# Output projection, expert bias and routing order ahead of an expert loop

### What does this kernel compute?

```python
lat_mix = jnp.concatenate([gqa_attention(...), diff_attention(...)], axis=-1)   # diff part: rms_norm per head
x = x + gt1 * (lat_mix @ w_o[l])
x = x + gt2 * moe_ffn(modulate(rms_norm(x, g_ffn[l]), sh2, sc2), w_router[l], ...)

def moe_ffn(h, w_router, b_router, w_in, b_in, w_out, b_out):     # 32 experts, 4 of them for each token
    logits = (xt @ w_router + b_router).astype(jnp.float32)
    top_val, top_idx = lax.top_k(logits, TOP_K)
    gates = jax.nn.softmax(top_val, axis=-1)
    ...                                                            # tokens sorted into blocks by expert
    def expert_block(args):
        xb, e = args
        hcat = xb @ w_in[e] + b_in[e]
        x_glu = jnp.minimum(hcat[:, :D_FF], SWIGLU_LIMIT)
        x_lin = jnp.clip(hcat[:, D_FF:], -SWIGLU_LIMIT, SWIGLU_LIMIT)
        act = x_glu * jax.nn.sigmoid(SWIGLU_ALPHA * x_glu) * (x_lin + 1)
        return act @ w_out[e] + b_out[e]
    ...                                                            # gated sum over a token's experts
```

### Which lines change?

The tiles of the output projection with odd numbers no longer begin ahead of `mix_ready`; each runs whole behind it. The bias matmuls go through the turning PSUM banks ahead of the first gather, and VectorE copies them and fills `y_slot` and `g_slot` ahead of the selection. ScalarE copies the transposed tokens ahead of the Exp. The router's weights lie in another part of SBUF and are loaded once x is complete (`x_ready`). In the expert loop the transposes of the hidden rows and of the gates become matmuls with the identity.

```diff
--- before.py
+++ after.py
@@ -249,7 +249,7 @@
     slab("wo0", 2)
     slab("wo1", 2)
     chunk(("norm", 2), ("router", 0), ("htok", 0), ("htok", 1), ("htok", 2), ("htok", 3), ("pos", 0),
-          ("gates", 0))
+          ("gates", 0), *(("bout", i) for i in range(4)))
     before_loop = len(slabs)
     chunk(("norm", 3))
     for s in range(2):
@@ -434,7 +434,7 @@
         cum = cut((BLOCKS - 1) * E)
         jobs_f = cut(MAX_JOBS + 3)
         jobs = cut(MAX_JOBS + 3).bitcast(I32)
-        w_rt = arena[:, ARENA - KD * E:].rearrange("p (a b) -> p a b", b=E)
+        w_rt = cut(KD, E)
         b_out_sb = cut(D)
         logits = cut(TT, E)
         top = cut(TT, 8)
@@ -446,7 +446,6 @@
         gate = cut(TT, E)
         slot_of = cut(TT, E)
         gates_t = cut(T)
-        assert cut.at <= ARENA - KD * E
         count = tiny[:, 400:432]
         gate_sum = tiny[:, 434:438]
 
@@ -572,8 +571,6 @@
         slots_ready = sem("slots_ready")
         y_init = sem("y_init")
         over_ready = sem("over_ready")
-        bout_ready = sem("bout_ready")
-        bout_read = sem("bout_read")
 
         pos_ready = sem("pos_ready")
         angle_ready = sem("angle_ready")
@@ -1104,26 +1101,27 @@
                     begin(key)
                 for k in range(k0, k1):
                     ins = nc.tensor.matmul(half(key, m % 2), wo[n][:, k, m * P:m * P + P], mix[:, k, :],
-                                           start=(k == 0 and m % 2 == 0), stop=(k == KD - 1 and m % 2 == 1))
+                                           start=(k == 0), stop=(k == KD - 1))
                 if k1 == KD and m % 2:
                     end(ins)
 
             arrived("wo0")
             for i in range(4):
                 copied(pe, ("oa", i))
-            for m in range(4):
+            for m in (0, 2):
                 wo_tile(0, m, 0, 4)
             for i in range(2):
                 pe.wait_ge(qk_square, 3 + i)
                 nc.tensor.matmul(psum[:, 4 + i, :], con("ones"), flat(sq[:, 2 * i:2 * i + 2, :]),
                                  start=True, stop=True).then_inc(onorm_ready, 1)
             arrived("wo1")
-            for m in range(4):
+            for m in (0, 2):
                 wo_tile(1, m, 0, 4)
             pe.wait_ge(mix_ready, 1)
             for n in range(2):
-                for m in range(4):
+                for m in (0, 2):
                     wo_tile(n, m, 4, KD)
+                    wo_tile(n, m + 1, 0, KD)
 
 
             norm(2)
@@ -1159,8 +1157,17 @@
                                        con("ident"), start=True, stop=True)
             end(ins)
             for c in range(4):
-                copied(pe, ("htok", c))
-            copied(pe, ("pos", 0))
+                begin(("bout", c))
+                if c == 0:
+                    pe.wait_ge(bout_in, 16)
+                    copied(pe, ("gates", 0))
+                for m in range(2):
+                    k = 2 * c + m
+                    ins = nc.tensor.matmul(half(("bout", c), m), b_out_sb[0:E, k * P:k * P + P],
+                                           gates_t[0:E, :], start=True, stop=True)
+                end(ins)
+            for c in range(4):
+                copied(pe, ("bout", c))
 
             def gather(s, halves, n):
 
@@ -1225,11 +1232,9 @@
                     pe.wait_ge(s.x_free[c % 2], i * 4 + (c // 2 + 1))
                     for m in range(4):
 
-                        out, of = psum[:, 6 + c % 2, m * P:m * P + width], h_cat[:, c, m * P:m * P + P]
-                        if halves == 2:
-                            ins = nc.tensor.transpose(out, of, con("ident"))
-                        else:
-                            ins = nc.tensor.matmul(out, of, con("fold"), start=True, stop=True)
+                        ins = nc.tensor.matmul(psum[:, 6 + c % 2, m * P:m * P + width],
+                                               h_cat[:, c, m * P:m * P + P],
+                                               con("ident" if halves == 2 else "fold"), start=True, stop=True)
                     ins.then_inc(s.x_ready, 1)
 
                 pe.wait_ge(s.x_copied, i * 2 + 2)
@@ -1242,7 +1247,8 @@
                 pe.wait_ge(s.y_copied, i * 2 + 2)
                 scatter(s, 4, i * 4 + 3)
                 for t in range(TT):
-                    ins = nc.tensor.transpose(psum[:, 2, t * P:t * P + P], gsel[:, t, :], con("ident"))
+                    ins = nc.tensor.matmul(psum[:, 2, t * P:t * P + P], gsel[:, t, :],
+                                           con("ident"), start=True, stop=True)
                 ins.then_inc(s.gates_turned, 1)
                 pe.wait_ge(s.act_ready, i + 1)
                 down(4)
@@ -1254,13 +1260,6 @@
                 scatter(s, 0, n * 4 + 1)
 
             gather(moe, 2, 1)
-            pe.wait_ge(bout_in, 16)
-            copied(pe, ("gates", 0))
-            for k in range(KD):
-                ins = nc.tensor.matmul(psum[:, 4 + k // 2, T * (k % 2):T * (k % 2) + T],
-                                       b_out_sb[0:E, k * P:k * P + P], gates_t[0:E, :], start=True, stop=True)
-                if k % 2:
-                    ins.then_inc(bout_ready, 1)
             with pe.Fori(0, PAIRS) as i:
                 def full(j):
                     n = SLABS_1 + j
@@ -1654,10 +1653,10 @@
 
             norm(2)
             apply(2)
+            for c in range(4):
+                copy(("htok", c), h_tok[:, c // 2, BANK * (c % 2):BANK * (c % 2) + BANK])
             act.wait_ge(top_ready, 1)
             nc.scalar.activation(top_e[:, :, 0:TOP_K], top_e[:, :, 0:TOP_K], ACT.Exp).then_inc(top_exp, 1)
-            for c in range(4):
-                copy(("htok", c), h_tok[:, c // 2, BANK * (c % 2):BANK * (c % 2) + BANK])
             read_ready(act, ("gates", 0))
             read_done(nc.scalar.activation(gates_t[0:E, :], bank(("gates", 0))[0:E, 0:T], ACT.Copy), ("gates", 0))
 
@@ -2102,6 +2101,13 @@
             ins = V.tensor_scalar(slot_of, slot_of, -1.0, None, ALU.add)
             read_done(ins, key)
             copied(dve, key)
+            for c in range(4):
+                key = ("bout", c)
+                read_ready(dve, key)
+                read_done(V.tensor_copy(y_moe[:, 2 * c:2 * c + 2, :], two(bank(key))), key)
+            for c in range(4):
+                copied(dve, ("bout", c))
+
             def one(e):
                 return slice(e, e + 1) if isinstance(e, int) else bass.ds(e, 1)
 
@@ -2186,17 +2192,13 @@
                     dve.wait_ge(dve_step, own.n)
                     dve.sem_inc(x_moe, 1)
 
-            select(moe, 2, (0, 1), 0)
             own.link(V.memset(y_slot, 0.0))
             own.link(V.memset(g_slot, 0.0))
             for c in range(2):
+                dve.sem_inc(moe.x_free[c], 1)
+            for c in range(2):
                 dve.sem_inc(moe.y_copied, 1)
-            for c in range(4):
-                dve.wait_ge(bout_ready, c + 1)
-                V.tensor_copy(y_moe[:, 2 * c:2 * c + 2, :], two(psum[:, 4 + c, :])).then_inc(bout_read, 1)
-            dve.wait_ge(bout_read, 4)
-            for c in range(2):
-                dve.sem_inc(moe.x_free[c], 1)
+            select(moe, 2, (0, 1), 0)
 
 
             for b in range(1, BLOCKS):
@@ -2545,9 +2547,8 @@
             own = Steps(pool, pool_step)
             G = nc.gpsimd
 
-            pool.wait_ge(q_ready, 1)
+            pool.wait_ge(x_ready, 1)
             pool.dma_start(w_rt, w_router.rearrange("(k p) n -> p k n", p=P)).then_inc(router_in, 16)
-            pool.wait_ge(x_ready, 1)
             pool.dma_start(b_out_sb[0:E, :], b_out).then_inc(bout_in, 16)
 
             pool.wait_ge(x_ready, 2)
```

### Where does the old version spend its time?

One profiled execution on the slowest core, in us unless ns is written; L12 is line 12 of the kernel. 1 busy time (PEld: TensorE's weight loads), 2 busy tenths in 40 slices (PEclk: granted clock), 3 DMA queues, 4 the chain that ended last, 5 costly groups with the idle time before them and its releaser, 6 DMA issues.

```text
span 2236.5 us, 24737 instructions
## 1 busy us (share of the span) xinstructions
PE 2058.4 (92%) x10100; PEld 1304.5 (58%) x10100; DVE 547.1 (24%) x1168; ACT 401.1 (18%) x743; POOL 174.5 (8%) x225
## 2 busy tenths in 40 slices
PE   6999998989898888888898989999999999989998
PEld 4644653334333333333333467677888888878887
DVE  1055332222212222111122252123102404510321
ACT  3124221111111111111111120111103224320211
POOL 0000000000000000000000000000191961000000
PEclk8999989999999999999999999999999999999999
DMA  9539949999999999999999964468044343534320
GB/s 362 191 128 387 353 166 418 407 418 418 417 417 417 418 417 417 418 418 418 418 418 418 413 255 151 150 234 341 9 151 150 116 156 122 192 124 155 124 107 19
DMA packets 164372, 627.79 MB, mean 281 GB/s; under 512 B 5232, under 2 KB 9456, under 8 KB 127824
## 3 DMA queue, kind: packets, MB, share of 16 engines
q1 hardware_dynamic: 163840, 625.39, 71.4%
q0 software_dynamic: 464, 1.44, 0.2%
HBM read 625.76 MB, written 1.05 MB: 280 GB/s over the span
## 4 chain that ended last, share of the span: by engine, by line
PE 74%; DMA 15%; DVE 6%; issue 2%; ACT 2%; SPq 1%; DVEq 0%; ACTq 0%
PE psum L921 31%; PE psum L1208 22%; DMA ring<-in_w_in_dram 14%; PE psum L932 2%; PE psum L1184 2%; PE psum L956 2%; PE psum L1448 1%; PE psum L1300 1%; PE psum L1474 1%; PE psum L1173 1%; PE psum L1106 1%; SPq L803 1%; DVE arena L2148 1%; DMA ring<-in_w_o_dram 1%; DMA ring<-in_w_qkv_dram 1%
## 5 line engine op out<-in xcount | busy, mean ns | idle before, releaser
L1208 PE MATMUL psum<-ring,arena 128*64 128x512 f32 x3168 | 714.3, 608 | 91.7 <-DMA ring<-in_w_in_dram 91.6
L921 PE MATMUL psum<-arena,ring 128*128 128x256 f32 (+1 forms) x3072 | 687.3, 387 | 16.4 <-ACT arena L1549 13.2
L921 PEld LDWEIGHTS psum<-arena,ring 128*128 128x128 f32 x3072 | 587.8, 192 | 113.2 <-issue 29.5
L1208 PEld LDWEIGHTS psum<-ring,arena 128*64 128x64 f32 x3168 | 238.8, 140 | 554.4 <-issue 500.4
L1665 ACT ACTIVATE arena<-psum 128x512 f32<-128x512 f32 (+1 forms) x155 | 88.6, 571 | 836.2 <-PE psum L1208 730.2
L2148 DVE TENSOR_TENSOR arena<-psum,arena 128x512 f32<-128x512 f32 (+1 forms) x68 | 42.8, 669 | 432.4 <-PE psum L1230 422.5
L1585 ACT ACTIVATE arena<-psum 128x512 f32<-128x512 f32 (+1 forms) x68 | 38.4, 572 | 369.4 <-PE psum L921 183.1
L2406 DVE SCALAR_TENSOR_TENSOR consts<-psum,smalls,consts 128x255 f32<-128x255 f32 (+1 forms) x88 | 38.4, 478 | 246.2 <-ACT consts L1797 245.4
L2135 DVE TENSOR_SCALAR arena<-consts,arena 128x64 f32<-128x64 f32 (+1 forms) x68 | 16.7, 310 | 328.2 <-PE psum L1208 328.2
L1184 PE MATMUL psum<-arena 128*128 128x256 f32 x288 | 70.3, 387 | 12.4 <-DVE arena L2124 11.6
L2554 POOL DMA_DIRECT2D arena<-in_pos_dram x1 | 0.6, 579 | 1024.3 <-DVE tiny L2231 1024.3
(11 more groups left out here) (343 smaller groups left out, 1552.0 us busy)
## 6 DMA issues: line engine op xcount, KB each, us to landing
ring<-in_w_in_dram SPq DMA_DIRECT2D x132, 2048.0 KB, 16.1
ring<-in_w_out_dram SPq DMA_DIRECT2D x66, 2048.0 KB, 18.0
ring<-in_w_ada_dram SPq DMA_DIRECT2D x36, 2048.0 KB, 13.9
ring<-in_w_up_dram SPq DMA_DIRECT2D x22, 2048.0 KB, 7.9
ring<-in_w_ret_dram SPq DMA_DIRECT2D x12, 2048.0 KB, 13.7
ring<-in_w_down_dram SPq DMA_DIRECT2D x16, 1408.0 KB, 6.0
ring<-in_w_qkv_dram SPq DMA_DIRECT2D x4, 2048.0 KB, 18.5
ring<-in_w_rout_dram SPq DMA_DIRECT2D x4, 2048.0 KB, 14.2
```

Source lines behind the costliest of these rows:

```text
L921: ins = nc.tensor.matmul(bank(c)[:, at:at + n], w[:, k, m * P:m * P + P], r, start=(k == 0), stop=(k == k_tiles - 1))
L1208: ins = nc.tensor.matmul(psum[at:at + CAP, p, :], act[:, k, CAP * e:CAP * e + CAP], w[:, kk, n0:n0 + BANK], start=(k < 3 - halves), stop=( ...
```

### What were the times without the change?

| what | value |
|---|---|
| median of 3 runs | 2236.16 us (2235.16 to 2238.27) |
| profiled execution, its own time | 2238.27 us |
| its span in the profile | 2236.5 us |
| TensorE (PE) busy | 2058.4 us, 92% |
| VectorE (DVE) busy | 547.1 us, 24% |
| ScalarE (ACT) busy | 401.1 us, 18% |
| mean DMA rate | 281 GB/s |
| chain that ended last | PE 74%, DMA 15%, DVE 6%, issue 2%, ACT 2% |

### Faster or slower?

Slower: a run takes 0.89% more time than it did.

| kernel | median | range |
|---|---|---|
| before | 2235.66 us (4 runs) | 2234.29 to 2238.27 |
| changed | 2256.14 us (4 runs) | 2252.59 to 2258.30 |

The ratio is 1.0089 with a 95% interval of 1.0070 to 1.0107: slower by 20.5 us, 15.6 to 23.9 by the interval. The forecast was 2247 us. The execution that was profiled took 2251.53 us, less than any of the four timed ones, and the attention ahead of the change happens to run 2.9 us earlier in it than in the trace of before (244.07 against 241.15 us at the first matmul of the projection). So its span, 2249.7 us, shows less of the loss than the median; stages are compared from the same matmul on. From that matmul to the end of the span the two traces differ by 16.1 us (2008.55 against 1992.43), so some 4 us of the median loss are not in this execution.

The account below looks back on a forecast made before the run. The prediction took the expert loop as bound by full DMA engines, idle just before it, so earlier delays pass through. Projection 4.3, routing with bias 5.2, router weights 0.7 and loop 1.0 sum to 11.2 us: 2247 us, range 2241 to 2253.

Parts of the forecast that it names:

- the way to the first expert products: From the output projection's first matmul to the first expert products: forecast to grow by 10.2 us.
- how the delay reaches the end: Ahead of the expert loop: a delay before the first product at 307.88 us reaches the end about one to one.
- the moved bias block: Bias matmuls, copies to y_moe and fills, now ahead of selection and gather: 3.4 us more, an estimate.
- the added matmuls of the loop: Expert loop: each pair's turn on TensorE about 1.4 us longer, hidden by full DMA queue except once, about 1 us.
- The last pair's added turn: Behind the expert loop: the one longer turn the DMA queue does not hide, about 1 us.
- The output projection: Around mix_ready: 32 more matmul records behind it cost 7.9 us, mix_ready comes 3.6 us earlier; net +4.3 us.
- The earlier `mix_ready`: Output projection: the norm's matmuls can start 16 records earlier, so mix_ready comes 3.6 us earlier.
- The late router weights: Ahead of the router: weights are loaded only after x is complete; 0.7 us allowed for a late landing.
- the Exp behind the four copies: Routing: the Exp waits for four htok copies behind the token transposes and ends about 1.8 us later.

### Why was the prediction wrong?

Said in one sentence, the prediction was that the time rises from 2236 to 2247 us, because the way to the first expert products grows by 10.2 us and the DMA-bound loop behind it passes that on. It was right in the direction and in how the delay reaches the end. Two of its steps failed: the price of the moved bias block, and the added matmuls of the loop, which were to be hidden. The kernel became 20.5 us slower (2235.66 to 2256.14 us, ratio 1.0070 to 1.0107), beyond the range's end of 2253.

**The main cause is the bias block in its new place, which was priced at 3.4 us.** Put back behind the gather with the rest of the change kept, the time fell by 10.5 us, to 2245.60 us; moved alone, it cost 6.0 us (2241.79 against 2235.82; ratio 1.0015 to 1.0035, so 3.4 to 7.8 us). In the traces, the way from the bias or gather to the first expert products went from 7.38 to 17.69 us, +10.3, and to 17.04 with the block moved alone. The step that failed is this term of the sum, 3.72 + 0.8 + 1.3 + 0.5 - 2.9 = 3.4 us. Two things in it were mis-sized:

- *The rate of TensorE.* The sum took 3.72 us for the bias matmuls from their old place, where the granted clock was 1.00. In the new place they took 7.16 us, and the gather 5.56 instead of 3.81, at a granted clock of 0.50 (1.2 of 2.4 GHz) from 288 to 318 us: 5.2 of the 10.3 us. Ahead of the fall TensorE had idled, 5.61 us until the router's weights were there. In the trace of before the clock fell at the same point, but was back at 1.00 from 298 us on, ahead of the gather. The Trainium skill, "TensorE: Matmul & The Clock Gate", Part 1, says that a hardware block sets the array's clock to half or full by how busy the array has been lately. The fall behind the idle time agrees, and with that idle time filled by useless matmuls the router ran at 0.97 and took 4.89 us instead of 7.01. The bias matmuls differ: they took 7.16 us there too, at 0.50, in a stretch in which TensorE shows as busy throughout. Nor is their slow clock left over from the router: in four of the five traces with the bias ahead of the gather the clock was back at 1.00 behind the router, fell to 0.50 within 1.5 us of the first bias matmul, and stayed there to the end of the bias. In two of them TensorE had been busy for 1.37 and 1.73 of the 3.00 us ahead of that fall. Ahead of the gather the bias took 7.10 to 7.16 us with most of the change around it and 5.76 when it was moved alone, and 3.71 us once it was put back behind the gather; why the clock is low in that place was not settled.
- *The steps of VectorE.* Behind the last bias matmul came a copy, a wait until the copies are complete, two fills, a wait and the selection, 4.10 us in which TensorE stood idle. The sum had 0.8 + 1.3 + 0.5 = 2.6 us for them, and doesn't say what the 0.5 is for; the copy and the fills measured 0.69 and 0.91 + 0.27 us, so the rest is the waits between them and the selection.

**The second step that failed is the loop, priced at 1 us as hidden behind the full DMA queue except once.** With transposes put back the time fell by 6.4 us, to 2249.78 us; with the matmuls alone in the old kernel it rose by 4.0 us (ratio 1.0004 to 1.0022). The last pair's added turn is worth what was said: from the last pair's last wait for a slab to the start of the job's last products 56.67 us became 57.92. What failed is "hidden". The turn of the hidden rows takes 4.06 us instead of two batches of 1.09 and 1.23, and the queue of loads bore that only in some executions: in three of five traces with matmuls the loop lost 4 to 8 us, and in none of three with transposes. The loss stands behind slabs that ran at half clock after a wait for a load (10.03 instead of 7.09 us); there the DMA share fell to 0.76 and the rate to 262 GB/s, where before it was 1.02 and 424. The traces with a loss have three to five such slabs, those without have one or none. Three pairs with one of them took 182.0 us with matmuls and 181.1 with transposes, against 180.8 without one. Why such slabs come often in some executions and not in others is open. As no trace with transposes has more than one, it is open too whether the matmuls make them more frequent; and so is the loop's exact price between 1.3 us and 6.4. The kernel before spreads as well, from 2232.04 us at a mean granted clock of 0.980 to 2239.95 at 0.973 over 19 runs. The Trainium skill, "Perfetto Trace Analysis", section Optimizing Tensor Performance, Transposes, asks for transposes rather than standard matmuls for such work. The 4.06 us against 1.09 and 1.23, and the 4.0 us that the matmuls alone cost, agree with it.

**The other terms stood.** The output projection was priced at 4.3 us; the traces have 3.25, and putting it back gave 3.8 us, though by the runs alone (ratio of that kernel 1.0053 to 1.0088) that is not clear of noise. The earlier `mix_ready`, which the price credits, is there: 15.80 us behind the first matmul of the projection instead of 19.28. The late router weights and the Exp behind the four copies were priced at 0.7 and 1.8 us; the traces have 0.8 and 1.5 for their stages, and no run undid either alone.

**The delay was passed on.** Counted from the projection's first matmul, the first load that the expert products release came 14.2 us later, the first load behind the 16 pairs 13.4 us later, since the loop between them took 924.83 us against 925.58, and the end of the span 16.1 us later. Of the 15.9 us at the first expert products 1.7 were won back by the first of these loads, as the first slabs ran at full clock (7.12 us to the release of the load instead of 8.83). That was luck: the slow first slabs belong to the one execution of the kernel before, as in the kernel with the loop's matmuls alone, where nothing ahead of the loop had changed, they took 7.13 us too. In the changed kernel's trace the loop lost nothing; whether the some 4 us by which its median loss exceeds the trace's come from the loop in other executions is not shown.

The three parts give back 10.5, 6.4 and 3.8 us when each is undone alone, 20.7 in all, next to the 20.5 us lost. As the intervals of these ratios are 7 to 8 us wide, and two of the parts cost less when alone, the agreement suggests that no large part is missing, and doesn't show that each price is exact.

### What carries over to other kernels?

The price of a matmul that moves is not its duration in the old place but the duration at the clock of the new one: look up the granted clock there, and what stands around it. A step that moves ahead of a chain brings its waits for completion with it, and they are to be counted one by one. "Hidden behind a full DMA queue" holds only up to the time at which the freed slot is needed; count that margin for a pair with a slow slab in it, not for a good one.

### What had not been expected of the hardware

Matmuls that stand back to back ran 7 us long at a granted clock of 0.50: the bias, 16 records with 32 partitions of weights, took 7.10 to 7.16 us in four traces ahead of the gather, 5.76 in a fifth, and 3.71 or 3.72 us in the three with it behind the gather. The clock had been back at 1.00 some 2 us ahead of it in four of the five, and in the trace of before it fell to 0.50 right behind the bias, with TensorE busy throughout. And the loop with the same instructions took 924.8 us in one kernel's trace and 929 to 933 us in others, by how often a slab took 10 us after a wait for a load. In the two traces that lost most, four of the five such slabs stand four pairs apart, 242 us from one to the next; no run here shows why.
